# Hybrid transformer block on eight cores: the first four levels of the block inverses held as 32 columns per head

## The chip, the cores and the metric

The kernel runs on all 8 cores of one Trainium2 chip, in fp32. Every core runs the same program on its own order of the token slots and writes 128 of the 1024 output rows. The metric is device time in microseconds of the slowest core, the median over runs.

## What is computed

One layer of a hybrid block: modulated RMS norm, one input projection, three mixers beside each other (a bidirectional gated delta rule, a latent attention, a differential attention), output projection, gated residual. What matters here is the delta rule. Per chunk, head and direction the reference builds a strictly triangular matrix from the keys and inverts one plus it:

```python
a_mat = jnp.where(strict, jnp.einsum('nbhik,nbhjk->nbhij', kb, kc) * dec, 0.0)
eye = jnp.eye(GDN_CHUNK, dtype=a_mat.dtype)
t_mat = lax.linalg.triangular_solve(eye + a_mat, jnp.broadcast_to(eye, a_mat.shape),
                                    left_side=True, lower=True)
u = t_mat @ (vc * bc[..., None])
w = t_mat @ (kb * eg)
```

The kernel uses chunks of 128 tokens in place of 64, and then steps a state through them.

## The kernel before, in words

Every matrix is 128 tokens by 128 tokens for each of H = 4 heads, so a tile of 128 partitions x 512 columns. The program of each engine is written out in order by hand, and the engines meet by counting semaphores alone. TensorE (PE) multiplies into PSUM, VectorE (DVE) reads PSUM and does most elementwise work, ScalarE (ACT) copies and takes exponentials, GpSimd (POOL) does elementwise work between SBUF tiles, SyncE (SP) issues the transfers.

The inverses are made for seven jobs in two groups: `INVERSES` has four slots in group 0 and three in group 1. A job takes both directions of a chunk in one matrix (upper triangle one direction, lower triangle the other), or a pair of slots. `row_values` (PE), `exponents` (DVE) and ACT's exponentials make the decays; `prepare` (DVE, L1802) multiplies them with the key products into `At`. It then makes the first inverse step, Q = identity - At masked to neighbours (L1817, L1819); PE turns it (`turn_q`, L908 to L912) and ACT copies the turned Q out of PSUM as P (L1367). Q lies in the tile where the inverse ends (`q_of`), P in its own buffer.

Then six levels double the size of the blocks that are inverted, from 2 to 128. In a level, for each slot:

- POOL masks P to M (L2118); N is Q masked, by POOL (L2123) for even slots and by DVE (L1834, `mask_n`) for odd ones.
- PE makes the at-product, At times M (`by_at`, L918); DVE masks it to X (`mask_x`, L1839).
- PE makes two N-products (`by_n`): N times X for P (L930) and X times N for Q (L937). In level 5 the jobs of kind "both" need Q alone.
- DVE subtracts them from P (L1848) and Q (L1851).

Each product here is four heads of 128x128 weights with 128 moving columns; in fp32 a head shows as two weight loads (PEld) and two multiplies. The orders by engine are: PE, all at-products of the level's slots, then all N-products; DVE, its masks N, then X of all slots, then the updates; POOL, M and N slot by slot. Level 0 is woven into the start: PE's turns, at-products and N-products alternate by slot, and DVE works through `prepare`, `mask_n` and `mask_x` in turn. Group 1 starts as the buffers of group 0 come free: ACT's `spread_rows` waits for the last Q of the slot before, and DVE (`inverses_out`, L1791, L1794) and POOL (`place_inverses`, L2087) write out the paired inverses of group 0 between the first steps of group 1. After both groups come the steps of the state and the two attentions.

The masks are one block of 15 pictures of 128x128 (`MASKS`), which SP loads during the projection; `alt` and `sib` name them by level.

Of the kernel before, what the change touches and what calls it, by code (L numbers as in the profile page):

```python
# [76 lines left out]
MASKS = ["neg_f", "neg_b"] + [f"sib{b}" for b in LEVELS] + [f"alt{b}" for b in LEVELS[1:]]  # L77
# [7 lines left out]
def hybrid_block(nc, x, halo_in, ctx_in, cols_d, const_d, masks_d, rope_d, ada_w, ada_g, gate_rows, w_in, w_uq, w_uk, w_uv, w_out,  # L85
                 out):
    es = ExitStack()
    with es:
# [39 lines left out]
        def per_head(ap):  # L128
            return ap.unsqueeze(2).broadcast_to([P, H, P])

# [144 lines left out]
        iv = [[inv_buf(b) for b in (0, 10, 20, 30)], [inv_buf(b) for b in (0, 10, 41)]]  # L275
# [5 lines left out]
        LAST_UPD = 2 * 6 * len(JOBS)  # L281

        def n_mask(g, lev, s):

            by_dve = s % 2 == 1
            count = sum(1 for gg, group in enumerate(INVERSES) for ll in range(6) for ss in range(len(group))
                        if (gg, ll, ss) <= (g, lev, s) and (ss % 2 == 1) == by_dve)
            return sm["n_dve" if by_dve else "n_pool"], count
# [18 lines left out]
        def need_state(eng, m):  # L307
# [89 lines left out]
            at_done qk_done q_step tr_mm p_done m_done n_pool n_dve x_mm xs_done pq_mm upd u_mul  # L397
# [304 lines left out]
        def _(pe):  # L702
# [186 lines left out]
            for g, group in enumerate(INVERSES):  # L889
# [24 lines left out]
                def by_at(lev, s):  # L914
                    n = inv_index(g, lev, s)
                    pe.wait_ge(sm["m_done"], n + 1)
                    for h in range(H):
                        last = mm(ps[:, 2 * s, h * P:(h + 1) * P], iv[g][s]["At"][:, h, :], iv[g][s]["M"][:, h, :],  # L918
                                  start=True, stop=True)
                    last.then_inc(sm["x_mm"], 1)  # L920

                def by_n(lev, s):
# [3 lines left out]
                    pe.wait_ge(*n_mask(g, lev, s))  # L926
                    both_ways = lev < 5 or JOBS[q][0] == "pair"
# [5 lines left out]
                    if lev == 0 and JOBS[q][1] == OWN:  # L933
# [8 lines left out]
                for s, q in enumerate(group):  # L942
                    turn_q(s, q)
                    if s >= 1:
                        by_at(0, s - 1)
                    if s >= 2:
                        by_n(0, s - 2)
                by_at(0, last_s - 1)
                by_n(0, last_s - 2)
                by_n(0, last_s - 1)  # L950
                for lev in range(1, 6):
                    for s in range(len(group)):
                        by_at(lev, s)
                    for s in range(len(group)):
# [139 lines left out]
            pe.wait_ge(sm["upd"], LAST_UPD)  # L1094
# [26 lines left out]
        def _(act):  # L1121
# [146 lines left out]
            def spread_rows(g, s):  # L1268
# [5 lines left out]
                else:  # L1274

                    act.wait_ge(sm["upd"], 2 * (inv_index(g - 1, 5, s) + 1))
# [71 lines left out]
            for g, group in enumerate(INVERSES):  # L1348
# [14 lines left out]
                for s, q in enumerate(group):  # L1363
                    act.wait_ge(sm["tr_mm"], q + 1)
                    if JOBS[q][1] == OWN:
                        act.wait_ge(sm["qk_done"], 2)
                    A(iv[g][s]["P"], ps[:, 2 * s, :], ACT.Copy).then_inc(sm["p_done"], 1)  # L1367
# [71 lines left out]
        def _(dve):  # L1439
# [340 lines left out]
            def inverses_out(q):  # L1780
# [6 lines left out]
                dve.wait_ge(sm["upd"], 2 * (inv_index(g, 5, s) + 1))  # L1787
# [10 lines left out]
            for g, group in enumerate(INVERSES):  # L1798
# [3 lines left out]
                def prepare(s, q):  # L1802
                    b = iv[g][s]
                    kk = [h3(ps[:, 2 * s + d, :]) for d in range(2)]
                    Qc = h3(q_of(q))
# [10 lines left out]
                    dve.wait_ge(sm["at_done"], total(n_at, q + 1))  # L1816
# [7 lines left out]

                def mask_n(lev, s):
                    if s % 2 == 0:
                        return
                    q = group[s]
                    n = inv_index(g, lev, s)
                    if lev > 0:  # L1830
                        dve.wait_ge(sm["upd"], 2 * (n - len(group)) + 2)
# [451 lines left out]
```

## Time and profile before

| what | value |
|---|---|
| median of 3 runs | 679.02 us (678.92 to 679.51) |
| the profiled execution | 681.14 us |
| span of its slowest core (core 6) | 679.3 us |
| spans of the eight cores | 675.5 to 679.3 us |
| busy: PE, DVE, POOL, ACT | 613.0, 372.6, 180.8, 174.9 us |
| group 0 from its first at-product to the end of level 5 | 380.5 to some 455 us |
| group 1 likewise | 482.0 to some 533.5 us |

The span runs from the first to the last instruction on one core, so the execution's own time has about 1.8 us around it. PE is the TensorE matmul, PEld the weight load, which overlaps it. The granted clock is the share of 2.4 GHz that TensorE was given; 0.50 is 1.2 GHz. A group of instructions of one line (L918) stands for that line of the kernel. A wait is put down to the instruction that released it last.

### The profile page before, as it was taken

Reading aid. Unit: us, or ns where it says so; the run is one execution under the profiler, and the core shown is the slowest. Engines: PE = TensorE matmul, PEld = TensorE weight load, DVE = VectorE, ACT = ScalarE, POOL = GpSimd, SP = SyncE. Lnnn points to the kernel's source line nnn. Section 1 sums busy time; section 2 is a strip of 40 time slices with the busy share of each in tenths; the row PEclk is TensorE's granted clock in tenths of the full one; section 3 lists DMA queues with packets and bytes.
Section 4 is the critical chain, followed back from the end, with each engine's and each line's share of the span. In section 5 each row is a group of like instructions: output and inputs, shape, how many; then the busy total and the mean of one; then the engine's idle time right before and its main releaser. Section 6 shows DMA issues by size and latency. Waiting matters only on the chain. (4 is left out here: it accounts for less than half of the span.)

```text
span 679.3 us, 8313 instructions; the slowest of 8 cores (675.5 to 679.3 us)
## 1 busy us (share of the span) xinstructions
PE 613.0 (90%) x3384; PEld 439.5 (65%) x3384; DVE 372.6 (55%) x624; ACT 174.9 (26%) x315; POOL 180.8 (27%) x156
## 2 busy tenths in 40 slices
PE   2989999999899999999998699994699889978885
PEld 2955555555655665555567699994699666856672
DVE  2711100101416535875467998989688775467762
ACT  5512200310301344424526300012000223333320
POOL 0000004110000121220101767545778562212200
PEclk9979999999999999999999799997699999989999
DMA  8997622201562110210110000000000002243000
GB/s 260 327 331 228 209 70 62 63 30 33 137 231 62 63 45 19 62 32 31 32 56 22 1 1 1 1 1 1 0 1 2 0 1 94 88 160 94 1 1 31
DMA packets 10599, 48.96 MB, mean 72 GB/s; under 512 B 1184, under 2 KB 1568, under 8 KB 8640
## 3 DMA queue, kind: packets, MB, share of 16 engines
q1 hardware_dynamic: 10560, 48.42, 22.6%
q8 instruction: 27, 0.44, 0.3%
q14 instruction: 12, 0.10, 0.0%
HBM read 45.27 MB, written 3.15 MB: 71 GB/s over the span
## 5 line engine op out<-in xcount | busy, mean ns | idle before, releaser
L692 PE MATMUL ps<-arena 128*128 128x512 f32 (+4 forms) x768 | 236.8, 465 | 0.0
L692 PEld LDWEIGHTS ps<-arena 128*128 128x128 f32 x768 | 130.5, 190 | 97.8 <-issue 90.2
L2118 POOL TENSOR_TENSOR arena<-arena 128x512 f32<-128x512 f32 x42 | 56.7, 1360 | 30.0 <-DVE arena L1848 22.1
L1724 DVE SCALAR_TENSOR_TENSOR arena<-arena,cols 128x1312 f32<-128x1312 f32 (+1 forms) x48 | 57.0, 1188 | 1.7
L918 PE MATMUL ps<-arena 128*128 128x128 f32 x336 | 44.8, 289 | 9.0 <-POOL arena L2118 9.0
L918 PEld LDWEIGHTS ps<-arena 128*128 128x128 f32 x336 | 42.0, 203 | 10.6 <-POOL arena L2118 10.6
L2046 POOL TENSOR_TENSOR arena<-arena 128x1024 f32<-128x1024 f32 (+1 forms) x4 | 5.6, 1402 | 158.0 <-PE ps L782 158.0
L937 PE MATMUL ps<-arena 128*128 128x128 f32 x336 | 45.0, 279 | 0.0
L930 PE MATMUL ps<-arena 128*128 128x128 f32 x312 | 43.1, 282 | 0.0
L937 PEld LDWEIGHTS ps<-arena 128*128 128x128 f32 x336 | 41.6, 195 | 0.2 <-DVE arena L1839 0.2
L1574 DVE TENSOR_TENSOR arena<-ps,arena 128x512 f32<-128x512 f32 (+1 forms) x6 | 3.3, 558 | 68.6 <-PE ps L782 37.6
L683 PE MATMUL ps<-arena 128*128 128x512 f32 (+1 forms) x96 | 39.1, 561 | 1.8 <-DVE arena L1504 1.8
L930 PEld LDWEIGHTS ps<-arena 128*128 128x128 f32 x312 | 39.2, 197 | 0.8 <-DVE arena L1839 0.7
L670 PE MATMUL ps<-arena 128*128 128x128 f32 (+1 forms) x176 | 24.2, 294 | 12.6 <-DVE arena L1466 12.4
L2123 POOL TENSOR_TENSOR arena<-arena 128x512 f32<-128x512 f32 x24 | 33.7, 1404 | 0.0
L1851 DVE TENSOR_TENSOR arena<-arena,ps 128x512 f32<-128x512 f32 x42 | 28.7, 685 | 6.6 <-PE ps L937 6.6
L670 PEld LDWEIGHTS ps<-arena 128*128 128x128 f32 (+1 forms) x176 | 22.6, 204 | 14.2 <-issue 12.7
L683 PEld LDWEIGHTS ps<-arena 128*128 128x128 f32 x96 | 18.8, 202 | 19.5 <-issue 18.3
L2156 POOL TENSOR_TENSOR arena<-arena,gates 128x512 f32<-128x512 f32 x11 | 15.1, 1377 | 56.9 <-DVE arena L1888 55.0
L1848 DVE TENSOR_TENSOR arena<-arena,ps 128x512 f32<-128x512 f32 x39 | 26.7, 686 | 5.1 <-PE ps L930 4.6
L1839 DVE TENSOR_TENSOR arena<-ps,arena 128x512 f32<-128x512 f32 x42 | 26.5, 678 | 5.4 <-PE ps L918 5.4
L1247 ACT ACTIVATE arena<-ps 128x1024 f32<-128x1024 f32 x6 | 6.1, 1023 | 80.4 <-PE ps L692 53.8
(268 smaller groups left out, 871.9 us busy)
## 6 DMA issues: line engine op xcount, KB each, us to landing
arena<-in_w_in SPq DMA_DIRECT2D x30, 512.0 KB, 3.7
arena<-in_ada_w SPq DMA_DIRECT2D x8, 1024.0 KB, 26.5
arena<-in_x SPq DMA_DIRECT2D x9, 512.0 KB, 10.4
arena<-in_ada_g SPq DMA_DIRECT2D x2, 2048.0 KB, 10.7
arena<-in_w_out SPq DMA_DIRECT2D x8, 512.0 KB, 6.6
dk_spill<-arena SPq DMA_DIRECT2D x1, 1280.0 KB, 10.8
dv_spill<-arena SPq DMA_DIRECT2D x1, 1280.0 KB, 15.1
arena<-dk_spill SPq DMA_DIRECT2D x1, 1280.0 KB, 5.4
```

What stands on the lines that cost most here:

```text
L670: last = nc.tensor.matmul(ps[:, 4 + q % 4, at:at + r], xin[0:r, t, k * P:(k + 1) * P], rs_diag[0:r, t, 0:r], start=True, stop=True)
L683: last = nc.tensor.matmul(ps[:, 3 * i + bank, at:at + w], w_ring[:, i, k * P:(k + 1) * P], hT[:, k, s:s + w], start=(k == 0), stop=(k == K ...
L692: last = nc.tensor.matmul(ps[:, 3 * parity + bank, at:at + w], w_ring[:, i % W_RING, k * P:(k + 1) * P], hT[:, k, s:s + w], start=(k == 0) ...
L918: last = mm(ps[:, 2 * s, h * P:(h + 1) * P], iv[g][s]["At"][:, h, :], iv[g][s]["M"][:, h, :], start=True, stop=True)
L930: last = mm(ps[:, 2 * s, h * P:(h + 1) * P], iv[g][s]["N"][:, h, :], iv[g][s]["X"][:, h, :], start=True, stop=True)
L937: last = mm(ps[:, 2 * s + 1, h * P:(h + 1) * P], iv[g][s]["X"][:, h, :], iv[g][s]["N"][:, h, :], start=True, stop=True)
L1724: op = V.scalar_tensor_tensor(out=dst[:, 0:n], in0=src[:, j:j + n], scalar=wj, in1=dst[:, 0:n], op0=ALU.mult, op1=ALU.add)
L1839: V.tensor_tensor(iv[g][s]["X"], h3(ps[:, 2 * s, :]), heads(cst(f"sib{LEVELS[lev + 1]}")), ALU.mult).then_inc(sm["xs_done"], 1)
L1848: V.tensor_tensor(iv[g][s]["P"], iv[g][s]["P"], h3(ps[:, 2 * s, :]), ALU.subtract).then_inc(sm["upd"], 1)
L1851: V.tensor_tensor(q_of(q), q_of(q), ps[:, 2 * s + 1, :], ALU.subtract).then_inc(sm["upd"], 1 if both_ways else 2)
L2118: G.tensor_tensor(b["M"], b["P"], mask, ALU.mult).then_inc(sm["m_done"], 1)
L2123: G.tensor_tensor(b["N"], h3(q_of(q)), mask, ALU.mult).then_inc(sm["n_pool"], 1)
```

## The change

Levels 0 to 3 work within blocks of 32, so P, Q, X and M are zero outside the four 32x32 blocks on the diagonal. The change holds them there as 32 columns a head (128 x 128 for four heads), where row r has the columns of its own block. The at-product takes as weights `tmp`, which is At masked to the diagonal blocks (a new dense mask on POOL), and M with 32 columns a head; the N-product takes N, which is still spread to 128x128, as weights, and X with 32 columns. Only the product for P is made. Q is DVE's transpose of P by blocks of 32. The first step comes from four ACT copies of At's diagonal blocks (32 partitions each), two small DVE passes and a transpose; the turns on PE and ACT's copies of P are gone. DVE's order at the start changes: `weigh` of a slot comes ahead of the first step of the slot before.

At level 4 (`DENSE`) everything becomes 128 columns a head again: POOL spreads P to M and Q to N for all slots, DVE spreads Q to its tile with a mask `diag32`, and the new P is made by ACT: a copy of the negated product from PSUM, then four copies of 32 partitions that put the old diagonal blocks in. Level 5 is as before. `upd` is split in `p_upd` and `q_upd`. The masks are 14 blocks, three of them with the compact pictures.

```diff
@@ -127,6 +130,23 @@
+        def small_cst(name):
+            i = COMPACT.index(name)
+            return masks[:, MASKS.index("c0") + i // 4, (i % 4) * BLK:(i % 4 + 1) * BLK
+                         ].unsqueeze(1).broadcast_to([P, H, BLK])
+        def h32(ap):
+            return ap.rearrange("p (h n) -> p h n", n=BLK)
+        def spread(ap):
+            return h32(ap).unsqueeze(2).broadcast_to([P, H, P // BLK, BLK])
+        def cells(ap):
+            return ap.rearrange("p h (b n) -> p h b n", n=BLK)
...
@@ -905,18 +963,17 @@
-                def turn_q(s, q):
-                    pe.wait_ge(sm["q_step"], 2 * (q + 1))
-                    for h in range(H):
-                        last = tr(ps[:, 2 * s, h * P:(h + 1) * P], q_of(q)[:, h * P:(h + 1) * P], ident)
-                    last.then_inc(sm["tr_mm"], 1)
...
+                        if lev < DENSE:
+                            last = mm(ps[:, 2 * s, h * BLK:(h + 1) * BLK], iv[g][s]["tmp"][:, h, :],
+                                      m_c(q)[:, h * BLK:(h + 1) * BLK], start=True, stop=True)
...
+                    if lev < DENSE:
+                        for h in range(H):
+                            last = mm(ps[:, 2 * s, h * BLK:(h + 1) * BLK], iv[g][s]["N"][:, h, :],
+                                      x_c(q)[:, h * BLK:(h + 1) * BLK], start=True, stop=True)
+                        last.then_inc(sm["pq_mm"], 2)
+                        return
...
@@ -1361,10 +1421,20 @@
                 for s, q in enumerate(group):
-                    act.wait_ge(sm["tr_mm"], q + 1)
...
-                    A(iv[g][s]["P"], ps[:, 2 * s, :], ACT.Copy).then_inc(sm["p_done"], 1)
+                    act.wait_ge(sm["at_done"], total(n_at, q + 1))
+                    for b in range(P // BLK):
+                        rows = slice(b * BLK, (b + 1) * BLK)
+                        op = A(h32(x_c(q))[rows], iv[g][s]["At"][rows, :, rows], ACT.Copy)
+                    op.then_inc(sm["at_c"], 1)
+                for s, q in enumerate(group):
+                    n = inv_index(g, DENSE, s)
+                    act.wait_ge(sm["pq_mm"], 2 * n + 1)
+                    A(iv[g][s]["P"], h3(ps[:, 2 * s, :]), ACT.Copy, scale=-1.0).then_inc(sm["p_upd"], 1)
+                    act.wait_ge(sm["p_upd"], p_updates(g, DENSE, s) - 1)
+                    for b in range(P // BLK):
+                        rows = slice(b * BLK, (b + 1) * BLK)
+                        op = A(iv[g][s]["P"][rows, :, rows], h32(p_c(s))[rows], ACT.Copy)
+                    op.then_inc(sm["p_upd"], 1)
...
@@ -1813,43 +1883,63 @@
-                    V.tensor_tensor(Qc, b["At"], heads(cst("sib1")), ALU.mult).then_inc(sm["q_step"], 1)
-                    dve.wait_ge(sm["q_step"], 2 * q + 1)
-                    V.tensor_tensor(Qc, heads(ident), Qc, ALU.subtract).then_inc(sm["q_step"], 1)
...
+                def first_step(s, q):
+                    dve.wait_ge(sm["at_c"], q + 1)
+                    V.tensor_tensor(h32(x_c(q)), h32(x_c(q)), small_cst("sib1"), ALU.mult).then_inc(sm["q_step"], 1)
+                    dve.wait_ge(sm["q_step"], 3 * q + 1)
+                    V.tensor_tensor(h32(q_c(q)), small_cst("ident"), h32(x_c(q)), ALU.subtract
+                                    ).then_inc(sm["q_step"], 1)
+                    dve.wait_ge(sm["q_step"], 3 * q + 2)
+                    V.transpose(p_c(s), q_c(q)).then_inc(sm["q_step"], 1)
...
+                    if lev < DENSE:
+                        op = V.tensor_tensor(cells(iv[g][s]["N"]), spread(q_c(q)), cell_mask(name), ALU.mult)
...
+                    if lev < DENSE:
+                        op = V.tensor_tensor(h32(x_c(q)), h32(ps[:, 2 * s, 0:P]), small_cst(name), ALU.mult)
...
+                    if lev < DENSE:
+                        dve.wait_ge(sm["pq_mm"], 2 * n + 2)
+                        V.tensor_tensor(p_c(s), p_c(s), ps[:, 2 * s, 0:P], ALU.subtract).then_inc(sm["p_upd"], 1)
+                        dve.wait_ge(sm["p_upd"], p_updates(g, lev, s))
+                        V.transpose(q_c(q), p_c(s)).then_inc(sm["q_upd"], 1)
+                        return
...
                 for lev in range(1, 6):
+                    if lev == DENSE:
+                        for s, q in enumerate(group):
+                            dve.wait_ge(sm["q_upd"], q_updates(g, lev - 1, s))
+                            V.tensor_tensor(cells(h3(q_of(q))), spread(q_c(q)), cell_mask("diag32"), ALU.mult
+                                            ).then_inc(sm["q_upd"], 1)
...
@@ -2108,25 +2207,36 @@
                         if lev == 0:
-                            pool.wait_ge(sm["p_done"], q + 1)
+                            pool.wait_ge(sm["at_done"], total(n_at, q + 1))
+                            G.tensor_tensor(b["tmp"], b["At"], heads(cst("diag32")), ALU.mult)
+                            pool.wait_ge(sm["q_step"], 3 * (q + 1))
...
+                        if lev < DENSE:
+                            op = G.tensor_tensor(h32(m_c(q)), h32(p_c(s)), small_cst(name), ALU.mult)
+                        elif lev == DENSE:
+                            op = G.tensor_tensor(cells(b["M"]), spread(p_c(s)), cell_mask(name), ALU.mult)
+                        else:
+                            op = G.tensor_tensor(b["M"], b["P"], heads(cst(name)), ALU.mult)
...
+                        if lev <= DENSE:
+                            op = G.tensor_tensor(cells(b["N"]), spread(q_c(q)), cell_mask(name), ALU.mult)
```

## Rows read from the trace of the kernel before

**Rows 1.** page, part 2: granted clock in 40 slices, in tenths
```profile
PEclk9979999999999999999999799997699999989999
```

**Rows 2.** windows, one level: us; busy PE, PEld, DVE, ACT, POOL; clock
```profile
410.90:422.40 11.50, 11.25 (x99) 10.88 (x98) 10.41 (x14) 0.00 (x0) 7.88 (x7) 1.00 0.01 1
```

**Rows 3.** timeline of that level: start us, us, instruction [idle before]
```profile
410.79 2.76 PEld L918 LDWEIGHTS ps<-arena 128*128 128x128 f32 x24
411.70 2.78 DVE L1834 TENSOR_TENSOR arena<-arena 128x512 f32<-128x512 f32 x2
412.21 1.72 POOL L2118 TENSOR_TENSOR arena<-arena 128x512 f32<-128x512 f32 x1
...
413.99 0.97 PEld L918 LDWEIGHTS ps<-arena 128*128 128x128 f32 x8 [0.44 <-POOL arena L2118]
415.14 0.97 PEld L930 LDWEIGHTS ps<-arena 128*128 128x128 f32 x8 [0.18 <-DVE arena L1839]
416.03 0.97 PEld L937 LDWEIGHTS ps<-arena 128*128 128x128 f32 x8
...
422.28 2.76 PEld L918 LDWEIGHTS ps<-arena 128*128 128x128 f32 x24
```

**Rows 4.** timeline, PE: where levels 1 and 4 begin, both groups
```profile
399.04 2.84 PE L918 MATMUL ps<-arena 128*128 128x128 f32 x24
...
433.87 2.84 PE L918 MATMUL ps<-arena 128*128 128x128 f32 x24
...
492.96 2.84 PE L918 MATMUL ps<-arena 128*128 128x128 f32 x24
...
517.27 2.84 PE L918 MATMUL ps<-arena 128*128 128x128 f32 x24
```

**Rows 5.** timeline, PEld: loads ahead of 20 products of 64 columns
```profile
572.11 2.31 PEld L1066 LDWEIGHTS ps<-arena 128*128 128x128 f32 x20
```

**Rows 6.** timeline, PEld: two sets at the low clock, group 0
```profile
386.12 1.83 PEld L918 LDWEIGHTS ps<-arena 128*128 128x128 f32 x8
387.83 1.83 PEld L930 LDWEIGHTS ps<-arena 128*128 128x128 f32 x8
```

**Rows 7.** windows where the clock fell, stayed and came back (PEclk)
```profile
36.60:40.00 3.40, 2.34 (x17) 2.05 (x16) 1.34 (x4) 1.29 (x3) 0.00 (x0) 0.98 0.99 333
40.00:43.40 3.40, 2.65 (x3) 1.17 (x4) 0.60 (x2) 1.29 (x2) 0.00 (x0) 0.50 1.02 337
...
613.40:616.80 3.40, 1.60 (x14) 1.36 (x13) 3.14 (x7) 1.69 (x3) 1.26 (x2) 1.00 0.98 345
616.80:620.20 3.40, 3.40 (x20) 2.39 (x19) 2.82 (x3) 0.00 (x0) 0.00 (x0) 1.00 0.27 102
...
482.00:487.30 5.30, 5.30 (x26) 5.30 (x27) 1.34 (x2) 0.60 (x1) 4.05 (x4) 0.53 0.00 0
```

**Rows 8.** groups by form, PE, 36.6 to 40.0: count, busy us, mean ns
```profile
L670 PE MATMUL ps<-arena 32*128 32x32 f32 x4 | 0.8, 282 | 0.0
L722 PE MATMUL ps<-cols,arena 128*128 128x4 f32 x4 | 0.5, 232 | 0.0
```

**Rows 9.** timeline: ACT's weights in group 0; POOL's first M in group 1
```profile
371.37 2.45 ACT L1360 ACTIVATE arena<-arena,gates 128x128 f32<-128x128 f32 x8
375.74 2.45 ACT L1360 ACTIVATE arena<-arena,gates 128x128 f32<-128x128 f32 x8
...
480.21 1.71 POOL L2118 TENSOR_TENSOR arena<-arena 128x512 f32<-128x512 f32 x1
```

**Rows 10.** groups by form, whole span: nearest rows for the new shapes
```profile
L1574 DVE TENSOR_TENSOR arena<-ps,arena 128x128 f32<-128x128 f32 x2 | 0.6, 292 | 33.6 <-PE ps L782 33.6
L1642 DVE COPY gates<-gates 128x80 f32<-128x80 f32 x1 | 0.2, 194 | 0.0
...
L2118 POOL TENSOR_TENSOR arena<-arena 128x512 f32<-128x512 f32 x42 | 56.7, 1360 | 30.0 <-DVE arena L1848 22.1 <-ACT arena L1367 7.9
L2068 POOL TENSOR_TENSOR arena<-arena 128x128 f32<-128x128 f32 x8 | 3.1, 398 | 71.5 <-DVE arena L1743 63.6 <-DVE arena L1737 7.9
```

More of the change, by code:

```diff
@@ L280, in inv_index, with p_c, q_c, x_c @@
             return 6 * sum(len(q) for q in INVERSES[:g]) + lev * len(INVERSES[g]) + s
-        LAST_UPD = 2 * 6 * len(JOBS)
+        def p_c(s):
+            return view(51 + 0.5 * s, H * BLK)
+        def q_c(q):
+            return view(191, H * BLK) if JOBS[q][1] == OWN else view(iv_base(q) + 6, H * BLK)
+        def x_c(q):
+            return q_of(q)[:, 0:P]
+        def m_c(q):
+            return q_of(q)[:, P:2 * P]
+        def iv_base(q):
+            g = 0 if q in INVERSES[0] else 1
+            return BASES[g][INVERSES[g].index(q)]
+        def updates(g, lev, s, of_p):
+            if of_p:
+                each = lambda gg, ll, ss: (2 if ll == DENSE else
+                                           1 if ll < 5 or JOBS[INVERSES[gg][ss]][0] == "pair" else 0)
+                return sum(each(gg, ll, ss) for gg, group in enumerate(INVERSES) for ll in range(6)
+                           for ss in range(len(group)) if (gg, ll, ss) <= (g, lev, s))
+            before = 7 * sum(len(q) for q in INVERSES[:g])
+            return before + (lev + (lev >= DENSE)) * len(INVERSES[g]) + s + 1
+        def p_updates(g, lev, s):
+            return updates(g, lev, s, True)
+        def q_updates(g, lev, s):
+            return updates(g, lev, s, False)
+        def q_spread(g, s):
+            return 7 * sum(len(q) for q in INVERSES[:g]) + DENSE * len(INVERSES[g]) + s + 1
+        LAST_Q = q_updates(1, 5, len(INVERSES[1]) - 1)
+        def n_by_dve(lev, s):
+            return s % 2 == 1 and lev != DENSE
         def n_mask(g, lev, s):
-            by_dve = s % 2 == 1
+            by_dve = n_by_dve(lev, s)
             count = sum(1 for gg, group in enumerate(INVERSES) for ll in range(6) for ss in range(len(group))
-                        if (gg, ll, ss) <= (g, lev, s) and (ss % 2 == 1) == by_dve)
+                        if (gg, ll, ss) <= (g, lev, s) and n_by_dve(ll, ss) == by_dve)
             return sm["n_dve" if by_dve else "n_pool"], count
@@ L932, in by_n @@
                         last.then_inc(sm["pq_mm"], 1)
-                    if lev == 0 and JOBS[q][1] == OWN:
+                    if lev == DENSE and JOBS[q][1] == OWN:
                         pe.wait_ge(sm["qk_done"], 2)
@@ L941, in _ @@
                 last_s = len(group)
[L942 to L945, printed above, removed]
+                for s in range(last_s):
+                    by_at(0, s)
                     if s >= 2:
                         by_n(0, s - 2)
-                by_at(0, last_s - 1)
                 by_n(0, last_s - 2)
@@ L951, in _ @@
                 for lev in range(1, 6):
-                    for s in range(len(group)):
+                    for s in range(last_s):
                         by_at(lev, s)
-                    for s in range(len(group)):
+                    for s in range(last_s):
                         by_n(lev, s)
@@ L2173, in constants @@
         m[f"alt{b}"] = (r // b == c // b) & np.where(even, r >= c, r <= c)
+    m["diag32"] = r // BLK == c // BLK
+    small = [np.take_along_axis(np.asarray(m[n], np.float32), BLK * (r // BLK) + np.arange(BLK)[None, :], axis=1)
+             for n in COMPACT] + 2 * [np.zeros((P, BLK), np.float32)]
+    for j in range(3):
+        m[f"c{j}"] = np.concatenate(small[4 * j:4 * j + 4], axis=1)
     return [np.ascontiguousarray(np.stack([np.asarray(m[n], np.float32) for n in names], axis=1))
```

85 lines of the change are left out of this document (50 added, 35 removed).

## The prediction

> **What bounds the kernel now.** I read the page's clock row first: the granted TensorE clock dips in slices 23, 28 and 29, which lie at the two start-ups of the inverses [rows 1]. Next the window of one of the levels: in 11.5 us PE is busy 11.25, DVE 10.41, POOL 7.88 [rows 2]. The timeline of that level shows what ends it [rows 3]: the first three sets of at-products are loaded from 410.79, the fourth at 413.99 behind POOL's mask, the N-products from 415.14, the next level's at 422.28. A "set" is four heads, eight loads and eight multiplies, and one follows another after 416.03 - 415.14 = 0.89 us. Twelve sets make 10.7 of the level's 11.49 us; with three slots nine make 8.0 us, and a level takes (517.27 - 492.96) / 3 = 8.10 [rows 4]. So PE sets the length of a level, with POOL's last mask ahead of the fourth slot.
>
> **Does a narrower product cost PE less?** Twenty loads of 128x128 with 64-column products behind them take 2.31 us [rows 5], 24 with 128 columns 2.76 and eight 0.97 [rows 3]. So a load follows another after (2.31 - 0.97) / 12 = 0.112 us with 64 columns and (2.76 - 0.97) / 16 = 0.112 with 128. The load of the weights sets the pace, and 32 columns save nothing per set; what PE saves is the Q-product, a third of the sets.
>
> **At the low clock** (granted 0.50, 1.2 GHz) a set follows another after 387.83 - 386.12 = 1.71 us, and eight loads take 1.83 against 0.97 [rows 6]. I take 1.70 for a compact set there, since the loads slow down as well; the lower bound is 0.89.
>
> **Which clock do the compact levels get?** At the start of each group PE idles behind DVE and the clock is low. Now it comes back while PE streams 128-column products without a gap: from 482.0 to 487.3 PE is busy throughout with a granted mean of 0.53, and from there it is full [rows 7]. After the change that stream has 32 columns. The place of the trace that is nearest to this lies from 36.6 to 40.0, where four products of 32 columns and four of 4 run among nine of 128 [rows 7, 8]. PE was busy 2.34 of 3.4 us there, and the clock fell to 0.50 at 40.0. From 613.4 to 616.8 PE was busy only 1.60 of 3.4 us, with products of 128 and 512 columns, and the clock stayed at 1.00 in and after it [rows 7]. By busy time I would have expected the reverse. I take it, as an inference from two places, that a stream of 32-column products does not bring 2.4 GHz back, so that the compact levels run at 1.2.
>
> The Trainium skill, page "TensorE: Matmul & The Clock Gate", section "What's actually happening", has the clock follow how busy PE has recently been. Read as busy time, that gives a gapless stream the full clock, which is the first rival below; here a busier stretch lost it.
>
> **The sum, by part.**
>
> *Group 0, start and level 0.* Removed: 28 turn-products (one set a slot), ACT's copy of P, two 128x512 passes of DVE a slot. Added: four ACT copies of 32 partitions a slot (eight of 128 columns took 2.45 us [rows 9], so 1.2), on DVE two passes and a transpose of 128 columns, on POOL a dense mask (`tmp`). The transpose is not in the trace: a COPY of 80 columns took 0.19, a two-input pass of 128 took 0.29, and two passes of 512 beside POOL 2.78 [rows 3, 10]. I take 0.29, the row of its own size; the ends are 0.19 and 1.39. ACT's first new copy stands behind its weights, which end at 378.2 [rows 9]. So DVE, which worked on until now, waits for it to some 379.4, and the first at-product comes at 380.9, not 380.52. From there DVE's two-input passes and POOL's, which hold each other up (the 2.78 above is two passes of 0.69), lead to the fourth slot's M at some 393, where it was 392.8. The four sets behind it, at 1.70, end at 400.3; level 1 began at 399.04 [rows 4]: **+1.3** (-2 to +3).
>
> *Group 0, levels 1 to 3.* Before 433.87 - 399.04 = 34.8 us [rows 4]. After 3 x 8 sets x 1.70 = 40.8. **+6.0.** It covers DVE: two contended masks 2.8, four X-masks, four subtractions and four transposes at 0.29, together 6.3 of 13.6 us (a transpose at 1.39 would make 10.7). It covers POOL: four masks of 128 columns at 0.40 and two dense at 1.36, 4.3 us [rows 10]. If the clock is full that cover shrinks to 7.1 us.
>
> *Group 0, level 4*, where P, Q and M expand to 128 columns. POOL has eight dense masks in the order M, N of each slot, where it had six; DVE has four expansions ahead of its X-masks. Counted from the first N-set of level 3: P of slot 0 is there at 2.2 (the set, its latency, 0.29); M of slot 3 is POOL's seventh mask, 2.2 + 7 x 1.36 = 11.7, and DVE's expansions cut in three times at 0.5, so 13.2. With its set and DVE's queue the first N-set starts at 15. Then eight sets, 7.1, at the full clock, as 128-column products have by then run for some 6 us. 22.1 less level 3's own 6.8 is 15.3 against 11.49: **+3.8** (+1.6 to +5).
>
> *Group 0, level 5.* P of level 4 now comes by ACT, a pass of 0.6 and four copies, 1.8 us a slot, against DVE's 0.69; POOL's M and, queued behind it, N wait for it. ACT keeps up with PE's 1.78 a slot: **+0.7** (0 to 1.5).
>
> *Group 1, start.* DVE has one slot's first step less ahead of the outputs of group 0's last jobs, and POOL places those, then makes the first M (480.21 [rows 9]) some 3 us earlier. The last N-sets at the low clock, which came back at 487.3, take part of it: **-2.0** (-4 to 0). *Levels 1 to 3*: before 517.27 - 492.96 = 24.3, after 3 x 6 x 1.70 = 30.6: **+6.3.** *Level 4*: last M at 2.2 + 5 x 1.36 + 3 x 0.5 = 10.5, its set 11.4, six N-sets 16.8, less 5.1 = 11.7 against 8.1: **+3.6** (+1.5 to +5). *Level 5*: **+0.8** (0 to 1.5).
>
> At nothing: one mask block less in SP's transfer, hidden as now; the renamed waits at the end; all behind the inverses, which only moves.
>
> 1.3 + 6.0 + 3.8 + 0.7 - 2.0 + 6.3 + 3.6 + 0.8 = **+20.5 us**. The profiled execution took 681.1 us (a span of 679.3 and 1.8 around it) and would take 701.6. The median of the runs is 679.0, 2.1 lower, so I forecast **699.5 us**. The ends of the terms give 9.4 to 28.3 more, 688 to 707; with what may lie outside them, 686 to 708.
>
> **Rivals.**
>
> *The clock is full in the compact levels (faster).* For it: PE streams there without gaps. Against: the stretch from 36.6. A compact level is then 8 x 0.89 = 7.1 us of PE, 7.5 with the holds between POOL and DVE, and 5.7 with three slots: 3 x 7.5 - 34.8 = -12.3 and 3 x 5.7 - 24.3 = -7.2. Level 4 has POOL's same chain behind shorter sets, +5.2 and +4.9; PE idles in it, the clock dips, and half of some 4.5 us at low is lost in each, +4.5. Starts -1 and -3, level 5 +1.5. Sum -7.4: **671.6 us**. It decides once the clock is full in 20.5 / 27.9 = 73% of the compact time. Chance 0.12.
>
> *The low clock does not slow a narrow set (faster).* If a compact set took 0.89 at either clock, the levels are as in the first rival, about **672 us**. The 1.83 against 0.97 for eight loads [rows 3, 6] speaks against it. Chance 0.02. The Trainium skill, the same page, section "LDWEIGHTS (loading the stationary operand)", puts a load at its columns over 1.2 GHz; read for either clock, that is this rival.
>
> *POOL's expansions cost double (slower still).* Their operand repeats blocks of 32, a shape that no POOL row has. At 2.7 us each, level 4 grows by 7 x 1.36 and 5 x 1.36 more: **716 us**. Chance 0.04.
>
> *Gain and loss meet*: the clock is full in about three quarters of the compact time, 679. Chance 0.02.
>
> That leaves 0.80 for the forecast. About 0.2% is what a measurement of this kernel can tell from no change. Slower by more: 0.80 + 0.04 = 0.84; within: 0.02; faster: 0.12 + 0.02 = 0.14. The range 686 to 708 holds the forecast's own case whole and leaves out the rivals, 0.20.
>
> **What the profile after would show.** Right: a granted clock of 0.50 from some 381 us to level 4; compact levels of 13.6 and 10.2 us with PE busy throughout and 64 and 48 loads in each; a level 4 of 15 us in which POOL releases the at-products. Wrong: a clock of 1.00 in those levels and a period under 8 us (first rival); that period at 0.50 (second); POOL masks over 2 us in level 4 (third); or DVE, not PE, full in a compact level, with transposes over 1 us.

## The result, and the profile after

| what | before | after |
|---|---|---|
| median | 679.2 us (678.92 to 679.51) | 700.1 us (699.91 to 700.15) |
| ratio, with its 95% interval | | 1.031 (1.0292 to 1.0328) |
| span of the slowest core | 679.3 us (core 6) | 698.1 us (core 3) |
| spans of the eight cores | 675.5 to 679.3 us | 695.7 to 698.1 us |

The changed kernel is 3.1% slower, where 699.5 us was forecast. One more execution of it took 797.35 us, with the granted clock of one die's cores at 0.76 to 0.79; executions with a die slowed like that occur with other kernels here too and are left out of the medians and ratios. The page's clock row of the kernel after, in 40 slices, answers to [rows 1].

```profile
PEclk9999999999999999999998555697556999999999
```

The dips of slices 23, 28 and 29 are now two long ones, slices 22 to 26 and 28 to 31 (core 3: low from 380 to 445 us and from 479 to 537): both groups from their first step to level 4. The windows of the kernel after, core 3, are a compact level of group 0, one of group 1, and level 4 of both groups (busy PE, PEld, DVE, ACT, POOL, then the clock); they answer to [rows 2].

```profile
412.66:426.31 13.65, 13.65 (x65) 13.65 (x66) 4.81 (x14) 0.00 (x0) 4.26 (x7) 0.50 0.00 0
502.90:513.14 10.24, 10.24 (x50) 10.24 (x50) 3.41 (x10) 0.00 (x0) 4.25 (x5) 0.50 0.00 0
439.96:456.68 16.72, 15.06 (x98) 14.79 (x99) 11.39 (x13) 5.92 (x16) 10.79 (x9) 0.76 0.00 0
533.62:544.51 10.89, 10.13 (x73) 9.76 (x74) 7.68 (x10) 4.08 (x11) 8.20 (x6) 0.86 0.01 2
```

In a compact level DVE fell from 10.41 to 4.81 us and POOL from 7.88 to 4.26. PE, which sets the length, is busy for the whole 13.65 us, at half clock, with eight sets in place of twelve: 13.65 / 8 = 1.706 us a set, against 0.89 before. The timeline of that level shows what the work looks like now [rows 3].

```profile
412.59 6.95 PEld L972 LDWEIGHTS ps<-arena 128*128 128x128 f32 x32
412.66 7.01 PE L972 MATMUL ps<-arena 128*128 128x32 f32 x32
412.88 0.29 DVE L1930 TENSOR_TENSOR arena<-arena,ps 128x128 f32<-128x128 f32 x1 [1.07 <-PE ps L986]
413.20 0.31 DVE L1932 STREAM_TRANSPOSE arena<-arena 128x128 f32<-128x128 f32 x1
413.25 0.46 POOL L2219 TENSOR_TENSOR arena<-arena 128x128 f32<-128x128 f32 x1
...
419.42 6.95 PEld L986 LDWEIGHTS ps<-arena 128*128 128x128 f32 x32
419.49 7.01 PE L986 MATMUL ps<-arena 128*128 128x32 f32 x32
```

No PE or PEld line has an idle time in brackets: nobody is waited for. DVE waits for PE (1.07 us), and the new small passes take 0.29, 0.31 and 0.46 us. Level 4 of group 0 on the same core:

```profile
439.96 6.17 PE L975 MATMUL ps<-arena 128*128 128x128 f32 x32
...
440.75 6.40 DVE L1967 TENSOR_TENSOR arena<-arena 128x512 f32<-128x512 f32 x4
...
447.07 2.47 DVE L1922 TENSOR_TENSOR arena<-ps,arena 128x512 f32<-128x512 f32 x4
447.80 1.62 PEld L993 LDWEIGHTS ps<-arena 128*128 128x128 f32 x8 [1.85 <-DVE arena L1922]
...
449.50 1.91 PE L1000 MATMUL ps<-arena 128*128 128x128 f32 x8
...
456.68 2.84 PE L975 MATMUL ps<-arena 128*128 128x128 f32 x24
```

The first N-set waits for DVE's X mask, which stands behind the four expansions (L1967); and the set at 449.50 takes 1.91 us where one at the full clock takes 1.06.

On this core the clock had come back at 444.6, fell again at 448.0, after PE had stood idle for 1.66 us, and was full once more from 451.4.

Both kernels can be laid beside each other by the starts of PE's stages. Those of before that [rows 4] don't have are 445.36 and 525.40 (level 5), 455.06 (its end in group 0) and 533.65 (the end of group 1), from the same timeline of PE.

| stage | before, us | after, us | change | forecast |
|---|---|---|---|---|
| up to level 1 of group 0 | 399.04 | 399.00 | 0.0 | +1.3 |
| levels 1 to 3 | 34.83 | 40.96 | +6.1 | +6.0 |
| level 4 | 11.49 | 16.72 | +5.2 | +3.8 |
| level 5 | 9.70 | 10.70 | +1.0 | +0.7 |
| up to level 1 of group 1 | 37.90 | 35.52 | -2.4 | -2.0 |
| levels 1 to 3 | 24.31 | 30.72 | +6.4 | +6.3 |
| level 4 | 8.13 | 10.89 | +2.8 | +3.6 |
| level 5 | 8.25 | 9.58 | +1.3 | +0.8 |
| all behind the inverses | 145.65 | 144.01 | -1.6 | 0 |
| span | 679.3 | 698.1 | +18.8 | +20.5 |

### The profile page after: what moved, and what is told of

Read it like the earlier page. It is cut to its first block and busy times, and to the rows that moved or that the text cites. A ratio compares the mean times of both kernels' runs of the same rounds, so it can differ in the third digit from the quotient of the medians.

```text
span 698.1 us, 7886 instructions; the slowest of 8 cores (695.7 to 698.1 us)
## 1 busy us (share of the span) xinstructions
PE 626.2 (90%) x3132; PEld 456.2 (65%) x3132; DVE 334.0 (48%) x628; ACT 192.4 (28%) x371; POOL 170.0 (24%) x166
## 5 line engine op out<-in xcount | busy, mean ns | idle before, releaser
L750 PEld LDWEIGHTS ps<-arena 128*128 128x128 f32 x768 | 130.6, 190 | 98.0 <-issue 90.4
L972 PE MATMUL ps<-arena 128*128 128x32 f32 x224 | 50.2, 402 | 23.7 <-POOL arena L2219 23.7
L972 PEld LDWEIGHTS ps<-arena 128*128 128x128 f32 x224 | 48.9, 332 | 24.5 <-POOL arena L2219 24.5
L986 PE MATMUL ps<-arena 128*128 128x32 f32 x224 | 49.5, 401 | 0.0
L986 PEld LDWEIGHTS ps<-arena 128*128 128x128 f32 x224 | 48.9, 333 | 0.0
L1432 ACT ACTIVATE arena<-ps 128x512 f32<-128x512 f32 x7 | 4.2, 597 | 113.8 <-PE ps L993 113.7
L2230 POOL TENSOR_TENSOR arena<-arena 128x512 f32<-128x512 f32 x23 | 32.3, 1405 | 0.0
L741 PEld LDWEIGHTS ps<-arena 128*128 128x128 f32 x96 | 18.2, 196 | 18.7 <-issue 17.8
L1469 ACT ACTIVATE arena<-ps,stat 128x1280 f32<-128x1280 f32 x12 | 15.9, 1327 | 37.6 <-DVE stat L2051 37.5
L2051 DVE TENSOR_REDUCE stat<-ps 128x1 f32<-128x1280 f32 x12 | 17.9, 1491 | 14.6 <-PE ps L1099 9.9
L2219 POOL TENSOR_TENSOR arena<-arena 128x128 f32<-128x128 f32 x28 | 13.8, 492 | 43.1 <-DVE arena L1930 38.4
L1930 DVE TENSOR_TENSOR arena<-arena,ps 128x128 f32<-128x128 f32 x28 | 8.1, 288 | 33.6 <-PE ps L986 33.6
L1256 ACT ACTIVATE arena<-ps 128x512 f32<-128x512 f32 (+2 forms) x24 | 11.3, 508 | 43.2 <-PE ps L920 43.1
```

The lines of the kernel that those rows point to most:

```text
L741: last = nc.tensor.matmul(ps[:, 3 * i + bank, at:at + w], w_ring[:, i, k * P:(k + 1) * P], hT[:, k, s:s + w], start=(k == 0), stop=(k == K ...
L750: last = nc.tensor.matmul(ps[:, 3 * parity + bank, at:at + w], w_ring[:, i % W_RING, k * P:(k + 1) * P], hT[:, k, s:s + w], start=(k == 0) ...
L972: last = mm(ps[:, 2 * s, h * BLK:(h + 1) * BLK], iv[g][s]["tmp"][:, h, :], m_c(q)[:, h * BLK:(h + 1) * BLK], start=True, stop=True)
L986: last = mm(ps[:, 2 * s, h * BLK:(h + 1) * BLK], iv[g][s]["N"][:, h, :], x_c(q)[:, h * BLK:(h + 1) * BLK], start=True, stop=True)
L1256: A(dst[:, s // P:(s + w) // P, h * P:(h + 1) * P], ps[:, bank, 0:w].rearrange("p (c n) -> p c n", n=P), ACT.Copy, scale=0.5 if GDN_TILES[ ...
L1469: A(prob[st % 4], ps[:, 2:5, :].rearrange("p a b -> p (a b)")[:, 0:TOK], ACT.Exp, bias=nmax[:, st:st + 1], accum_out=lsum[:, st:st + 1]).t ...
```

## The experiments

The account to be tested is the prediction's: at 2.4 GHz a narrow set costs as much as a wide one, a stream of 32-column products does not bring that clock back, and so the compact levels run at half clock. Against it stand: that the clock falls for another reason (new waits of PE, another mix of work) and the narrow products are innocent; and that DVE, POOL and level 4 make the loss. Eight kernels ran, one of them twice, all made from the changed kernel by the edits shown. Four of them (wide64, at128, burst, mfirst32) have no interval, so they are read by their stages. Unless said otherwise a stretch is of the slowest core.

### wide128: the compact products with 128 moving columns

Everything stays compact as in the changed kernel. Only the moving operand of the compact products reads 128 columns of the same tile, not 32, and the product goes to the head's own 128 columns of PSUM; DVE reads the first 32 of each. The other 96 columns are never read.

```diff
-                            last = mm(ps[:, 2 * s, h * BLK:(h + 1) * BLK], iv[g][s]["tmp"][:, h, :],
-                                      m_c(q)[:, h * BLK:(h + 1) * BLK], start=True, stop=True)
+                            last = mm(ps[:, 2 * s, h * P:h * P + 128], iv[g][s]["tmp"][:, h, :],
+                                      q_of(q)[:, P + h * BLK:P + h * BLK + 128], start=True, stop=True)
...
-                            last = mm(ps[:, 2 * s, h * BLK:(h + 1) * BLK], iv[g][s]["N"][:, h, :],
-                                      x_c(q)[:, h * BLK:(h + 1) * BLK], start=True, stop=True)
+                            last = mm(ps[:, 2 * s, h * P:h * P + 128], iv[g][s]["N"][:, h, :],
+                                      q_of(q)[:, h * BLK:h * BLK + 128], start=True, stop=True)
```

> The changed kernel, with 128 moving columns in each compact product instead of 32. The 96 columns more are neighbours in the tile and their results are read by nobody; loads, their number and all other engines' work stay. Theory A (the stream of 32-column products is what keeps the clock at 1.2 GHz; a set costs the same at 32 and 128 columns, as the load sets its pace): granted clock 1.00 from late in level 0, compact levels of 7.1 to 7.9 us (four slots) and 5.4 to 6.2 us (three), 671.6 us in all, 664 to 678, a ratio to the kernel before near 0.989. Rival B (the clock is low for another reason that the change brings, such as the idle PE of the start-ups or the rhythm of the waits): clock 0.50 as in the changed kernel, levels of 13.66 and 10.24 us, 700 us. Rival C (wider products cost PE time by themselves): clock 1.00, but sets over 1.0 us.

Measured: 671.5 us, beside 680.9 for the kernel before on that chip; ratio 0.9893 (0.977 to 1.0016). The same kernel again in more rounds:

> The same kernel as wide128, timed in more rounds beside the two kernels that build on it, for an interval against the kernel before. Expected 671 to 672 us, 1.0 to 1.3% under the kernel before.

671.6 us, 0.9885 (0.9852 to 0.9917). So four times as many columns per product make the changed kernel over 28 us faster (700.1 to 671.5), and the compact layout 1.1% faster than the kernel before. The windows of the first of the two kernels, core 7: the start of group 0, the end of its level 0, level 1, and the low stretch in level 4.

```profile
381.20:395.50 14.30, 9.90 (x44) 9.32 (x45) 11.83 (x23) 2.45 (x8) 10.92 (x11) 0.52 0.00 1
395.50:397.81 2.31, 2.31 (x23) 2.31 (x22) 1.20 (x4) 0.00 (x0) 0.78 (x2) 1.00 0.00 0
397.81:404.95 7.14, 7.14 (x66) 7.14 (x65) 5.21 (x14) 0.00 (x0) 4.32 (x7) 1.00 0.00 0
426.20:433.00 6.80, 5.41 (x25) 5.41 (x26) 2.70 (x5) 1.52 (x5) 2.56 (x2) 0.50 0.00 0
```

The clock came back at 395.5, before level 1, and the level took 7.14 us, not 13.65, with the same count of loads and products. The start has nearly the same waits as in the changed kernel, so those don't keep the clock low. The edit also moves the products in PSUM, to each head's own 128 columns; the next kernel has them there too.

### wide64: 64 moving columns

The same edit with 64 in place of 128.

> The same with 64 moving columns. Theory A does not say where between 32 and 128 columns the clock comes back: either as with 128 (about 672 us, levels of 7.5 us) or as with 32 (700 us, levels of 13.66 us), or now and then. Rival B: 700 us.

Its executions took 723.0, 721.8 and 706.0 us. The profiled one is the last; in it cores 2 and 3 have a mean clock of 0.889 and 0.893, and the other six, which are read here, 0.904 to 0.909 and spans of 695.0 to 700.2 us (changed kernel: 695.7 to 698.1). On core 0 the clock is 0.50 from 380 to 441 us, as with 32 columns. Its window in level 1, and PE's timeline there:

```profile
400.00:407.00 7.00, 7.00 (x35) 7.00 (x34) 1.69 (x6) 0.00 (x0) 0.00 (x0) 0.50 0.00 0
```
```profile
405.22 7.03 PE L986 MATMUL ps<-arena 128*128 128x64 f32 x32
```

A set costs 7.03 / 4, as much as one of 32 columns, and the clock does not return. Twice the columns cost nothing and bring nothing; four times as many change the level. Since the products lie in PSUM as in wide128, and the loads and the other engines' work are the same, the number of moving columns is the only thing that differs between the two.

### at128: wide at-products, narrow N-products

Of wide128's edit only the at-products keep the 128 columns; the N-products have 32.

> 128 moving columns in the compact at-products alone; the N-products keep 32. Half the sets of a level are wide, in one run of four (three) sets, 6.8 us at the low clock, and the other half narrow. Theory A: the clock comes back in the wide half and is lost again in the narrow one or holds through it; levels between 7.5 and 13.6 us, total between 672 and 700 us, I expect some 685. Rival B: 700 us.

676.0 us, where some 685 was expected. PE's timeline of core 3, whose clock was granted in full at 403.4, low from 406.8 and full again from 413.6:

```profile
408.02 6.49 PE L972 MATMUL ps<-arena 128*128 128x128 f32 x32
...
417.84 3.82 PE L972 MATMUL ps<-arena 128*128 128x128 f32 x32
421.50 3.66 PE L986 MATMUL ps<-arena 128*128 128x32 f32 x32
424.99 0.36 PE L975 MATMUL ps<-arena 128*128 128x128 f32 x1
```

With half of the sets wide the full clock comes back, some 24 us after it fell, later than with all of them wide (14 us), and on two of eight cores it dipped once more. The last three lines show the price at the full clock: level 3, with four wide sets and four narrow ones, takes 424.99 - 417.84 = 7.15 us, against 7.14 with all eight wide. Narrow products save PE nothing there either.

### burst: the full clock, then the narrow stream

32 products of 128 columns ahead of level 1, in both groups, with results that nobody reads (each is 2 multiplies); the compact products are narrow as in the changed kernel.

```diff
+                for _ in range(32):
+                    mm(ps[:, 1, 0:P], ident, cst("triu"), start=True, stop=True)
                 for lev in range(1, 6):
```

> The changed kernel with 32 more products (64 loads) of 128 columns, whose results nobody reads, on PE between level 0 and level 1 of each group. It tells whether a 32-column stream only fails to bring the full clock back or also fails to hold it. The burst costs some 5 us at the low clock and 4 at the full one, about 9 us a group. If the narrow stream holds a full clock: 1.00 through levels 1 to 3, levels of 7.5 and 5.7 us, total 671.6 + 18 less what level 0's tail gains, about 688 us. If it does not: the clock is back at 0.50 a few us into level 1, total 700 + 18 - 2 = about 715 us. Rival B (another cause): the burst itself does not bring the clock back.

709.1 us, nearer to the expectation's second case (some 715) than to its first (688). PE's timeline of core 6, and its windows: the burst and the narrow sets behind it, the moment of the fall, and the compact levels from 417 on.

```profile
399.15 9.44 PE L1012 MATMUL ps<-const 128*128 128x128 f32 x64
408.43 3.66 PE L972 MATMUL ps<-arena 128*128 128x32 f32 x32
411.92 5.40 PE L986 MATMUL ps<-arena 128*128 128x32 f32 x32
417.13 7.01 PE L972 MATMUL ps<-arena 128*128 128x32 f32 x32
```
```profile
401.00:413.00 12.00, 12.00 (x99) 12.00 (x98) 1.52 (x5) 0.00 (x0) 0.00 (x0) 0.90 0.00 1
413.50:417.00 3.50, 3.50 (x20) 3.50 (x19) 1.34 (x5) 0.00 (x0) 2.96 (x5) 0.53 0.00 0
417.00:440.00 23.00, 23.00 (x110) 23.00 (x109) 8.24 (x24) 0.00 (x0) 5.50 (x9) 0.50 0.00 1
```

The burst brought the clock to 1.00 at 403.5, and the first narrow sets ran at the full pace, 3.66 us for 32. At 413.7 it fell, while PE had not been idle for one moment since 394 us, and it stayed at 0.50 until level 4 (447.8). On all eight cores it lasted some 10 us. So the low clock of the compact levels is no leftover of the start: the narrow stream loses the full clock as well as failing to bring it back. The burst added 9.28 us in group 0 (399.15 to 408.43), and the level behind it saved 4.95 (8.70 against 13.65), where the expectation had counted about 1; that is most of the difference to 715.

### wide128_again and wide128_xfirst: level 4

With the full clock in the compact levels, level 4 is what is left of the cost. Two edits to the 128-column kernel. The first (its label reads as a repeat, but it is this edit): POOL makes the M of all slots at level 4, then the N of all slots.

```diff
+                    if lev == DENSE:
+                        name = f"alt{LEVELS[lev + 1]}"
+                        for s, q in enumerate(group):
+                            pool.wait_ge(sm["p_upd"], p_updates(g, lev - 1, s))
+                            G.tensor_tensor(cells(iv[g][s]["M"]), spread(p_c(s)), cell_mask(name), ALU.mult
+                                            ).then_inc(sm["m_done"], 1)
+                        for s, q in enumerate(group):
+                            pool.wait_ge(sm["q_upd"], q_updates(g, lev - 1, s))
+                            G.tensor_tensor(cells(iv[g][s]["N"]), spread(q_c(q)), cell_mask(name), ALU.mult
+                                            ).then_inc(sm["n_pool"], 1)
+                        continue
```

> The kernel with 128-column compact products (as wide128) and one more edit: at level 4 POOL makes the M of all slots first and then the N of all slots, in place of M, N slot by slot. In wide128 the first N-set of level 4 in group 0 began 10.2 us after the level did (429.46 against 419.25), behind the fourth at-set, which waited for POOL's seventh mask. With the fourth M as POOL's fourth mask the at-sets come 1.6 us apart, and the first N-set then waits for DVE's first X mask, which stands behind its four expansions (they end 7.2 us after the level's begin): it begins at 7.9 us. So if POOL's order sets level 4: level 4 of group 0 goes from 19.1 to 16.7 us and that of group 1 some 1.6 shorter, PE's gaps shrink to under 1 us each and the clock dip of level 4 starts later or is gone, in all 3.5 to 6 us under wide128's 671.5: some 667 us. If level 4 is set by something else (DVE's expansions alone, or the clock), the gain is under 1 us and the time stays at 671.

666.6 us (some 667 expected); 0.9791 (0.9772 to 0.981). PE's timeline in level 4 of group 0, core 0:

```profile
418.41 2.84 PE L975 MATMUL ps<-arena 128*128 128x128 f32 x24
421.75 1.16 PE L975 MATMUL ps<-arena 128*128 128x128 f32 x8 [0.49 <-POOL arena L2214]
426.25 2.08 PE L993 MATMUL ps<-arena 128*128 128x128 f32 x8 [3.34 <-DVE arena L1922]
...
436.17 2.84 PE L975 MATMUL ps<-arena 128*128 128x128 f32 x24
```

The first N-set came 7.84 us after the level began (7.9 expected), behind DVE. But PE stood idle for 3.34 us there, where gaps under 1 us were expected, and the clock fell as before (0.50 from 425.1 to 431.9), so the level took 17.8 us, not 16.7. The total came out as expected all the same, because level 4 of group 1 gave more than was counted for it: 12.81 us against wide128's 15.30, a gain of 2.5 where 1.6 was expected, beside 1.3 in group 0 (19.06 to 17.76).

The second edit adds to the first: DVE's expansions stand behind its X masks, and ACT waits for the one of its slot, since P's new tile lies over the compact Q.

```diff
+                    act.wait_ge(sm["q_upd"], q_spread(g, s))
                     A(iv[g][s]["P"], h3(ps[:, 2 * s, :]), ACT.Copy, scale=-1.0).then_inc(sm["p_upd"], 1)
...
+                    for s in range(last_s):
+                        mask_x(lev, s)
                     if lev == DENSE:
                         for s, q in enumerate(group):
                             dve.wait_ge(sm["q_upd"], q_updates(g, lev - 1, s))
...
-                    for s in range(last_s):
-                        mask_x(lev, s)
```

> The kernel before this one in this list, with a further edit: DVE's four expansions at level 4 stand behind its X masks, not ahead of them, and ACT's write of P waits for the expansion of its slot. POOL's masks are then no longer held by DVE's expansions (1.27 us each, not 1.7), the first N-set waits for POOL's fifth mask alone and begins some 6.5 us after the level does, 1 to 1.5 us earlier than with the other edit alone; the expansions move beside the N-sets, where DVE and ACT have some time, but PE's first updates of Q come later. If the N-sets set the level from then on: 1 to 2.5 us less than the other edit, some 665 us. If the updates of Q, now behind the expansions, become what level 5 waits for: equal to it or up to 2 us slower.

661.1 us; 0.9716 (0.9697 to 0.9736), the fastest kernel of this study, 2.8% under the kernel before and 5.6% under the changed one (661.1 / 700.1). The edit gave 5.5 us, more than the 1 to 2.5 expected. Windows of core 0: the rest of level 0 with levels 1 to 3, level 4, level 5; then the timeline of level 4 and of POOL behind it.

```profile
395.00:418.46 23.46, 23.46 (x212) 23.46 (x211) 17.41 (x46) 0.00 (x0) 14.33 (x18) 1.00 0.00 1
418.46:429.90 11.44, 11.22 (x98) 10.87 (x97) 10.02 (x12) 5.24 (x15) 10.35 (x8) 1.00 0.00 1
429.90:443.52 13.62, 9.73 (x82) 9.16 (x81) 10.79 (x15) 4.62 (x11) 7.08 (x5) 1.00 0.01 2
```
```profile
418.46 4.06 PE L975 MATMUL ps<-arena 128*128 128x128 f32 x32
...
422.69 1.13 PE L993 MATMUL ps<-arena 128*128 128x128 f32 x8 [0.16 <-POOL arena L2219]
...
423.17 6.19 DVE L1973 TENSOR_TENSOR arena<-arena 128x512 f32<-128x512 f32 x4
...
430.04 1.27 POOL L2245 TENSOR_TENSOR arena<-arena 128x512 f32<-128x512 f32 x1 [1.23 <-DVE arena L1943]
```

POOL's masks, free of DVE's expansions, come fast enough for the at-sets; the N-sets start 4.2 us after the level does (6.5 were expected), the clock stays at 1.00, and level 4 takes 11.44 us, as in the kernel before (11.49). What was put off is paid in part in level 5, 13.62 us against 9.70: POOL's N of the first slot, queued ahead of its next M, waits for DVE's update of Q, which now stands behind the expansions (the last line). That was the expectation's other case; it cost, but less than level 4 and the clock gave. Levels 4 and 5 of both groups together took 44.5 us, 5.6 less than with the first edit alone.

### mfirst32 and xfirst32: the same edits at 32 columns

> The changed kernel as it is (32 columns), with POOL's order at level 4 alone changed: the M of all slots first, then the N. In the changed kernel the first N-set of level 4 in group 0 began 7.84 us after the level did, behind DVE's X mask that stands behind the four expansions, and its at-sets ran at the low clock, 1.7 us each, about as fast as POOL's masks came. So POOL's order should gain nothing in group 0 at the start of the N-sets, under 0.5 us, and at most 1.5 us in group 1: 698.5 to 700 us. If POOL's order had set level 4 also here, it would be 696 us.

702.2 us, above the 698.5 to 700 expected. In group 0 the stages are as expected: the first N-set came 8.1 us after the level began (439.85 to 447.93) behind DVE's X mask, and level 4 took 16.95 us (16.72 in the changed kernel). In group 1, where up to 1.5 us was expected from the edit, level 4 became 2.6 us longer: 13.48 us (533.75 to 547.23) against 10.89. PE's timeline of core 5 there:

```profile
533.75 4.45 PE L975 MATMUL ps<-arena 128*128 128x128 f32 x24
540.14 1.89 PE L993 MATMUL ps<-arena 128*128 128x128 f32 x8 [1.95 <-DVE arena L1922]
...
547.23 1.98 PE L975 MATMUL ps<-arena 128*128 128x128 f32 x16
```

PE stood idle for 1.95 us behind DVE's X mask, and the first N-sets ran at the low clock, 1.89 us for one; in the changed kernel all six there ran at the full clock. POOL's order gains nothing where the at-sets themselves take 1.7 us, and in group 1 of this run it lost.

> The changed kernel with 32 columns and both edits of level 4 (POOL's M ahead of its N; DVE's expansions behind the X masks, ACT's write of P waiting for them). It separates the price of the layout's end from that of the clock. In the changed kernel and in mfirst32 the first N-set of level 4 began 7.84 and 8.08 us after the level did, behind DVE's X mask; now it waits for the fourth at-set and its X mask alone, some 6.9 us at the low clock for at-sets of 1.7 us, and no longer for the expansions. So if the account is right (the clock costs what levels 1 to 3 show, level 4's order costs only some us): level 4 of group 0 goes from 16.7 to about 15.7 us and that of group 1 from 10.9 to about 10, with levels 1 to 3 unchanged at 13.66 and 10.24: 697.5 to 699.5 us, still 2.7% slower than before. If the expansions and masks at level 4, and not the clock, were most of the loss, the same two edits that gave the 128-column kernel 10 us would give as much here: 690 us.

722.2 us beside 702.1 for the kernel before: a ratio of 1.0282 (1.0237 to 1.0328). This ran on another chip, where the kernel before took 21 to 23 us more than on the others (702.1 us), so only the ratio and the stages are compared. The window of core 7 ahead of the inverses:

```profile
85.00:377.00 292.00, 288.35 (x999) 162.75 (x998) 107.01 (x183) 75.27 (x131) 32.91 (x39) 0.92 0.20 59
```

There the granted clock is 0.92, while the kernel before had 1.00 in the same 292 us on the first chip. Levels 1 to 3 took 40.96 us (420.98 to 461.94) and 30.72, to the hundredth as in the changed kernel. Levels 4 and 5 together took 25.88 us (461.94 to 487.82) against 27.42, and 20.36 (554.07 to 574.43) against 20.47. So the two edits gave the 32-column kernel 1.6 us by these stages, and the 128-column one 10.5. The ratio says the same within its interval: 1.028 x 679.2 = 698.4 us (695.3 to 701.5), beside 700.1. Level 4 itself gained more than expected, but level 5 of group 0 took over half of that back: 12.97 us for level 4 (461.94 to 474.91, some 15.7 expected), 12.91 for level 5 against 10.70. The two edits bring little while the compact levels run at the low clock, and the loss stays.

## Why the prediction was right

**PE sets the length, and the load sets PE's pace.** Right. Compact levels of 13.66 and 10.24 us, PE busy throughout; at the full clock eight sets take 7.15 us with half of them narrow and 7.14 with all of them wide (at128, wide128). The set at low clock was put at 1.70 and took 1.706.

**The clock of the compact levels.** This step decided the sign. It rested on two places of the trace of before [rows 7, 8] and was called an inference; wide128 against the changed kernel, 671.5 against 700.1 us, and wide64, which differs from wide128 in the columns alone and stays low, show it, and burst shows that the full clock is lost in such a stream too. That the inference held is in part luck. Its place was thin: from 29.84 to 36.6 eleven of the same 32x32 products had run among 53 others at a granted 1.00, and no run tests whether the four behind them had a part in the fall at 40.0. Why the number of moving columns decides the clock stays open. The first rival, priced at 671.6 us, is what wide128 does: its mechanism was sound and its condition not met. Its parts fit too: compact levels of 7.14 us (7.5) and 16.47 / 3 = 5.5 (5.7), and a level 4 of group 0 that is 19.06 - 11.49 = 7.6 us longer (419.25 to 438.31), against 5.2 and half of the 4.5 for the clock's dip.

By the Trainium skill, page "TensorE: Matmul & The Clock Gate", section "What's actually happening", the clock follows how busy the array has recently been. Read as time in which PE has work in flight, the rows disagree: 13.65 us busy of 13.65 at a granted 0.50. The second rival fell with 1.706 us a set: eight loads took 1.78 us at half clock and 0.97 at full, so the 128 columns over 1.2 GHz of the same page, section "LDWEIGHTS (loading the stationary operand)", an estimate of 107 ns, agree with the full clock alone (112 ns).

**Group 0, start: +1.3 forecast, 0.0 measured.** The first at-product came at 380.72 (380.9 forecast), behind the wait for ACT's four copies that was named:

```profile
377.89 2.54 ACT L1427 ACTIVATE arena<-arena 32x128 f32<-32x128 f32 x8
379.17 0.29 DVE L1893 TENSOR_TENSOR arena<-arena 128x128 f32<-128x128 f32 x1 [3.49 <-ACT arena L1427]
```

What was mis-sized is the rest of level 0: slot 3's M, put at some 393, ended at 392.1, its set began at 392.16, and the four sets from there took 6.84 us, as forecast. So level 1 began at 399.00, 1.3 us sooner than the 400.3 counted.

**Level 4: +3.8 and +3.6 forecast, +5.2 and +2.8 measured.** Mis-sized in group 0, and released by another engine than was said. The term took POOL's seventh mask as the last thing that the first N-set waits for, from there all N-sets at the full clock. In the trace the N-sets began 7.84 us after the level, which is 14.7 from the first N-set of level 3 (15 forecast), but behind DVE's X mask, and the clock was at 0.50 for two of the eight sets: they took 8.88 us (447.80 to 456.68), not 7.1. The four at-sets ran there in one piece, so the sign "POOL releases the at-products" failed in group 0; DVE's expansions, counted as three holds of 0.5 us, stood in a row of 6.40 us ahead of the X masks. Group 1 had the full clock for all six and came in under its term. Mfirst32 shows that POOL's order was not the bound in group 0.

**Level 5 and the start of group 1** were right within 0.5 us. POOL's expansions cost 1.39 us in the mean, so an operand that repeats blocks of 32 costs no more than another (third rival refuted).

**Behind the inverses: 0 forecast, -1.6 measured.** The cause is in the profiled execution of before: core 6 had a low stretch there that core 3 after has not. Its window:

```profile
603.20:606.60 3.40, 3.37 (x4) 1.51 (x5) 2.00 (x4) 0.00 (x0) 0.00 (x0) 0.52 0.00 0
```

Core 1 of before has the same stretch, and these two cores took 145.65 us from the end of group 1 to their own end. The other six cores of before took 144.0 to 144.3 us (core 3: 531.46 to 675.5), and all eight cores after 144.0 to 144.1. So it is no effect of the change. The spans differ by 18.8 us and the medians by 20.9, because the profiled execution of before lay 2 us above its median, which the forecast had taken off.

**How near the number came** is in part luck. Without the stretch behind the inverses the stages add up to +20.4 us against +20.5 forecast, but the start and level 4 of group 0 missed by -1.3 and +1.4, level 4 of group 1 by -0.8 and the levels 5 by +0.3 and +0.5, and these cancel.

## What to carry to other kernels

Before narrowing a product, look at what paces it. Here each load brings one short fp32 product: fewer moving columns saved TensorE nothing, and they cost it the full clock for as long as the stream lasted. If the narrow layout is worth having for the other engines, keep the product wide and read only a part of it; here that turned 3.1% slower into 1.1% faster. Then look at the stage in which the layout is undone, since a pass that isn't needed yet (here DVE's expansions) held up two engines and, by the gap that it made on PE, the clock.

## What was not expected of the hardware

- A gapless stream on PE can lose the full clock: in burst it was granted 1.00 at 403.5 us and 0.50 at 413.7, with PE busy for 12.00 of 12.00 us from 401 to 413.
- 64 moving columns were no better than 32 (a set of 7.03 / 4 us, clock 0.50 for 61 us), while 128 ran at 1.00. Counts between these were not tried.
- One edit of DVE's order gave 5.5 us, over twice the most that was expected. With it PE's idle time of 3.34 us is down to 0.16, and the low stretch of level 4, which all eight cores had in group 0 (425 to 432 us on core 0) and six in group 1, is gone on all eight, in both groups.
- VectorE's transpose of 128x128 fp32 by blocks of 32 took 0.31 us (mean 312 ns), near the two-input pass of that size, 0.29.
